# Block one's up- and down-projection: high weights times both parts of a row in one 512-column product

## The edit

For each weight tile the two products with `w_hi` become one product of 512 columns, whose moving operand is the high and the low part of the row side by side. It writes all of the bank: `w_hi*x_hi` in the first half and `w_hi*x_lo` in the second. `w_lo*x_hi` stays a product of 256 columns and is added into the first half. VectorE's `tensor_reduce` adds the halves. `hn_hi` and `hn_lo`, and `up_hi` and `up_lo`, become two parts of one tensor each. In the up-projection the relu reads VectorE's sum (semaphore `up_sum`) in place of the bank, and ScalarE writes the square twice, the second time rounded into `up_hi`, where VectorE had copied it. In the down-projection the sum is made ahead of the multiplication by the norm's factor.

```diff
--- before.py
+++ after.py
@@ -127,6 +127,7 @@
 
 FIRST_ROWS = 5
 VALUES_AT = 6
+UP_PITCH = FF2 * 2 + 4608 // T
 AHEAD = {"in_t": (3, 1), "up": (3, 1), "down": (2, 1), ("ffn1", 0): (2, 0), ("ffn2", 0): (2, 0), ("conv_in", 0): (2, 0),
          ("ffn1", 1): (2, 0), ("conv_in", 1): (2, 0), ("ffn2", 1): (3, 1),
          ("ffn2_out", 1): (2, 1)}
@@ -564,6 +565,7 @@
         self.source_lo = sem("source_lo")
         self.up_v = sem("up_v")
         self.up_lo = sem("up_lo")
+        self.up_sum = sem("up_sum")
 
 
 def kernel_program(nc, streams, consts, params, x_cm, ctx_cm, out_cm, blocks=(1, 2)):
@@ -589,15 +591,15 @@
                 for n in range(SLOTS)]
         w_hi = sb("w_hi", [P, SLOTS, SLOT_TILES * P], F32R)
         res = sb("res", [P, KT, 2 * T])
-        hn_hi = sb("hn_hi", [P, KT, 2 * T], F32R)
-        hn_lo = sb("hn_lo", [P, KT, 2 * T], F32R)
+        hn_both = sb("hn_both", [P, 2, KT, 2 * T], F32R)
+        hn_hi, hn_lo = hn_both[:, 0, :, :], hn_both[:, 1, :, :]
         hid = sb("hid", [P, FF2 * 2 * T])
         hid_at = free[0] - 4 * FF2 * 2 * T
         work_at = free[0]
         work = sb("work", [P, 14336])
 
-        up_hi = nc.alloc_sbuf_tensor_at("up_hi", [P, FF1, T], F32R, offset=hid_at)
-        up_lo = nc.alloc_sbuf_tensor_at("up_lo", [P, FF1, T], F32R, offset=work_at + 4 * 4608)
+        up_both = nc.alloc_sbuf_tensor_at("up_both", [P, 2, UP_PITCH, T], F32R, offset=hid_at)
+        up_hi, up_lo = up_both[:, 0, 0:FF1, :], up_both[:, 1, 0:FF1, :]
         hid_hi = nc.alloc_sbuf_tensor_at("hid_hi", [P, FF2, 2 * T], F32R, offset=hid_at)
         hid_lo_a = nc.alloc_sbuf_tensor_at("hid_lo_a", [P, FF2 - 2, 2 * T], F32R, offset=work_at + 4 * 4096)
         hid_lo_b = nc.alloc_sbuf_tensor_at("hid_lo_b", [P, 2, 2 * T], F32R, offset=work_at + 4 * 2048)
@@ -855,6 +857,36 @@
                 for k in order:
                     mm = high_passes(k)
             mm.then_inc(used[slot_of(lin, g, c)], 1)
+
+        def joined_product(pe, lin, g, c, wait_part, x_hi, x_both, start=True, stop=True, half=0):
+
+            wait_split(pe, lin, g, c)
+            slot, to = slot_of(lin, g, c), bank[2 * parity(lin, g) + half]
+            rows = lin.tiles[c]
+
+            def low_pass(k):
+                if g.at == 0:
+                    wait_part(0, k)
+                return pe.matmul(to[:, 0:T], w_lo[slot][:, k * P:(k + 1) * P], x_hi(k), start=False, stop=False)
+
+            def high_pass(k):
+                if g.at == 0:
+                    wait_part(1, k)
+                return pe.matmul(to.rearrange("p (u t) -> p u t", u=2), w_hi[:, slot, k * P:(k + 1) * P], x_both(k),
+                                 start=(start and k == 0), stop=(stop and k == rows - 1))
+
+            high_pass(0)
+            if g.at == 0:
+                low_pass(0)
+                for k in range(1, rows):
+                    low_pass(k)
+                    mm = high_pass(k)
+            else:
+                for k in range(rows):
+                    low_pass(k)
+                for k in range(1, rows):
+                    mm = high_pass(k)
+            mm.then_inc(used[slot], 1)
 
         def normed_hi(w):
             return lambda k: hn_hi[:, k, 0:w]
@@ -1545,9 +1577,9 @@
             lin, n = PLAN["up", l], 2 * l + 1
             for g in turns(pe, lin):
                 wait_banks(pe, lin, g)
-                split_product(pe, lin, g, 0, bank[2 * parity(lin, g)][:, 0:T],
-                              lambda part, k: pe.wait_ge((s.norm_hi, s.split_normed)[part], KT * n + k + 1),
-                              lambda k: hn_hi[:, k, T:2 * T], lambda k: hn_lo[:, k, T:2 * T], by_row=True)
+                joined_product(pe, lin, g, 0,
+                               lambda part, k: pe.wait_ge((s.norm_hi, s.split_normed)[part], KT * n + k + 1),
+                               lambda k: hn_hi[:, k, T:2 * T], lambda k: hn_both[:, :, k, T:2 * T])
                 if isinstance(g.m, int) and g.m == 1:
                     norm_pe(pe, n)
 
@@ -1664,10 +1696,10 @@
             for g in turns(pe, lin):
                 wait_banks(pe, lin, g)
                 for c in range(lin.cpg):
-                    split_product(pe, lin, g, c, bank[2 * parity(lin, g)][:, 0:T],
-                                  lambda part, k: pe.wait_ge(s.up_lo, FF1 * l + 8 * c + k + 1),
-                                  lambda k: up_hi[:, 8 * c + k, :], lambda k: up_lo[:, 8 * c + k, :],
-                                  start=(c == 0), stop=(c == lin.cpg - 1))
+                    joined_product(pe, lin, g, c,
+                                   lambda part, k: pe.wait_ge(s.up_lo, FF1 * l + 8 * c + k + 1),
+                                   lambda k: up_hi[:, 8 * c + k, :], lambda k: up_both[:, :, 8 * c + k, :],
+                                   start=(c == 0), stop=(c == lin.cpg - 1))
 
 
         def compress_row(act, l, which, lin, g, c):
@@ -1848,13 +1880,14 @@
             lin = PLAN["up", l]
             for g, prev in turns_behind(act, lin):
                 if prev is not None:
-                    wait_products(act, lin, prev)
+                    act.wait_ge(s.up_sum, prev.m + (FF1 * l + 1))
                     q = parity(lin, prev)
-                    act.activation(tmp2[:, q, 0:T], bank[2 * q][:, 0:T], ACT.Relu).then_inc(drained[q], 1)
+                    act.activation(tmp2[:, q, T:2 * T], tmp2[:, q, 0:T], ACT.Relu).then_inc(drained[q], 1)
                     act.drain()
                     if not (isinstance(prev.m, int) and prev.m < 2):
                         act.wait_ge(s.up_lo, prev.m + (FF1 * l - 1))
-                    act.activation(tmp3[:, q, 0:T], tmp2[:, q, 0:T], ACT.Square).then_inc(s.up_v, 1)
+                    act.activation(tmp3[:, q, 0:T], tmp2[:, q, T:2 * T], ACT.Square)
+                    act.activation(up_hi[:, prev.m, :], tmp2[:, q, T:2 * T], ACT.Square).then_inc(s.up_v, 1)
                 if g is not None:
                     splits_ahead(split_high, act, lin, g, PLAN["down", l])
                     if isinstance(g.m, int) and g.m == 3:
@@ -1923,8 +1956,10 @@
                 if l < DEPTH - 1 and g.m:
                     row_low(dve, 2 * l + 2, g.m - 1)
                 wait_products(dve, lin, g)
-                dve.tensor_tensor(tmp2[:, q, 0:T], bank[2 * q][:, 0:T], lnb[:, T:2 * T],
-                                  ALU.mult).then_inc(drained[q], 1)
+                dve.tensor_reduce(tmp2[:, q, 0:T], bank[2 * q].rearrange("p (u t) -> p t u", u=2), AX_X,
+                                  ALU.add).then_inc(drained[q], 1)
+                dve.drain()
+                dve.tensor_tensor(tmp2[:, q, 0:T], tmp2[:, q, 0:T], lnb[:, T:2 * T], ALU.mult)
                 dve.drain()
                 dve.tensor_tensor(res[:, g.m, 0:T], tmp2[:, q, 0:T], res[:, g.m, 0:T],
                                   ALU.add).then_inc(s.res_row, 1)
@@ -2072,13 +2107,16 @@
             out_dve(dve, l)
             lin = PLAN["up", l]
             for g, prev in turns_behind(dve, lin):
+                if prev is not None:
+                    q = parity(lin, prev)
+                    wait_products(dve, lin, prev)
+                    dve.tensor_reduce(tmp2[:, q, 0:T], bank[2 * q].rearrange("p (u t) -> p t u", u=2), AX_X,
+                                      ALU.add).then_inc(s.up_sum, 1)
                 if g is not None:
                     splits_ahead(split_low, dve, lin, g, PLAN["down", l])
                 if prev is not None:
                     q = parity(lin, prev)
                     dve.wait_ge(s.up_v, prev.m + (FF1 * l + 1))
-                    dve.tensor_copy(up_hi[:, prev.m, :], tmp3[:, q, 0:T])
-                    dve.drain()
                     dve.tensor_tensor(up_lo[:, prev.m, :], tmp3[:, q, 0:T], up_hi[:, prev.m, :].bitcast(F32),
                                       ALU.subtract).then_inc(s.up_lo, 1)
             last = l == DEPTH - 1
```

## The program it belongs to

```python
# block one, in each of two layers; T = 256 positions, D = 1024, D_FF = 4096
h = rmsnorm(x, norm2_g)              # 256 x 1024
u = relu(h @ w_up) ** 2              # 256 x 4096
x = x + u @ w_down                   # 256 x 1024
```

## The kernel as it stood

| what | value |
|---|---|
| time, median of 3 runs | 2816.7 us (2816.5 to 2818.31) |
| the profiled execution's own time | 2819.7 us |
| its span | 2817.5 us |
| TensorE matmul busy | 2736.7 us, 97% |
| VectorE busy | 1790.5 us, 64% |
| ScalarE busy | 1056.1 us, 37% |
| chain that ended last, on TensorE | 86% |
| mean granted TensorE clock | 0.993 |

### One profiled run, no edit

The page is one execution under the profiler, slowest core; times in us unless marked ns, Lnnn a source line. Parts: engine busy times, 40 slices in busy tenths (PEclk is TensorE's granted clock), DMA queues, the critical chain, the costliest instruction groups (busy, mean ns, idle before and its releaser), DMA issues.

```text
span 2817.5 us, 45112 instructions
## 1 busy us (share of the span) xinstructions
PE 2736.7 (97%) x16508; PEld 2331.2 (83%) x16508; DVE 1790.5 (64%) x3059; ACT 1056.1 (37%) x1667; POOL 192.0 (7%) x184
## 2 busy tenths in 40 slices
PE   8999999999999999999999999999999999899998
PEld 8669999589988888775777788888788888689998
DVE  8466666566675655597675665655765557757665
ACT  4355443456342221335344322222322213554443
POOL 1000000000000000032213000000000000134000
PEclk9999999999999999999999999999999999999999
DMA  5535554545534443322432244443344433244554
GB/s 202 207 110 193 180 182 159 197 147 184 180 135 149 141 140 132 109 71 70 138 127 67 90 142 149 141 142 127 135 141 147 139 127 125 79 128 158 170 178 157
DMA packets 118649, 401.16 MB, mean 142 GB/s; under 512 B 12928, under 2 KB 20992, under 8 KB 118144
## 3 DMA queue, kind: packets, MB, share of 16 engines
q1 hardware_dynamic: 115408, 392.48, 41.3%
q10 hardware_dynamic: 3120, 7.07, 0.7%
HBM read 398.45 MB, written 1.05 MB: 142 GB/s over the span
## 4 chain that ended last, share of the span: by engine, by line
PE 86%; DVE 5%; issue 4%; DMA 1%; ACT 1%; POOL 1%; DVEq 1%; ACTq 0%; POOLq 0%; SPq 0%
PE bank L839 24%; PE bank L846 24%; PE bank L843 24%; PE bank L1600 2%; DMA ring<-weights 1%; PE bank L2146 1%; PE bank L2505 1%; PE bank L2502 1%; PE bank L2499 1%; DVE work L2267 1%; DVE hn_lo L1072 1%; PE bank L937 1%; POOL w_lo L800 1%; PE bank L1329 1%; PE bank L2175 1%
## 5 line engine op out<-in xcount | busy, mean ns | idle before, releaser
L776 ACT ACTIVATE w_hi<-ring 128x1024 fp32r<-128x1024 f32 (+1 forms) x548 | 572.6, 1046 | 1192.3 <-DMA ring<-weights 1192.2
L800 DVE TENSOR_TENSOR w_lo<-ring,w_hi 128x1024 fp32r<-128x1024 f32 (+1 forms) x538 | 658.7, 1225 | 532.2 <-ACT w_hi L776 528.1
L843 PE MATMUL bank<-hn_hi,w_hi 128*128 128x256 f32 (+1 forms) x2880 | 905.4, 333 | 0.0
L846 PE MATMUL bank<-hn_lo,w_hi 128*128 128x256 f32 (+1 forms) x2880 | 905.1, 333 | 0.0
L843 PEld LDWEIGHTS bank<-hn_hi,w_hi 128*128 128x128 f32 x2880 | 548.5, 190 | 52.2
L846 PEld LDWEIGHTS bank<-hn_lo,w_hi 128*128 128x128 f32 x2880 | 548.5, 190 | 52.2
L839 PE MATMUL bank<-hn_hi,w_lo 128*128 128x256 f32 (+1 forms) x2880 | 577.3, 336 | 11.2 <-DVE w_lo L800 7.7
L839 PEld LDWEIGHTS bank<-hn_hi,w_lo 128*128 128x128 f32 x2880 | 458.4, 190 | 72.5 <-issue 11.1
L843 PE MATMUL bank<-hid_hi,w_hi 128*128 128x512 f32 (+1 forms) x704 | 248.7, 362 | 0.0
L846 PE MATMUL bank<-hid_lo_a,w_hi 128*128 128x512 f32 (+1 forms) x640 | 226.2, 362 | 0.0
L967 DVE SCALAR_TENSOR_TENSOR conds<-ring,con 128x1024 f32<-128x1024 f32 x106 | 130.9, 1235 | 48.3 <-DMA ring<-weights 31.1
(11 more groups left out here) (350 smaller groups left out, 3086.8 us busy)
## 6 DMA issues: line engine op xcount, KB each, us to landing
ring<-weights SPq DMA_DIRECT2D x694, 512.0 KB, 3.4
ring<-weights SPq DMA_DIRECT2D x32, 384.0 KB, 3.1
ring<-weights SPq DMA_DIRECT2D x32, 256.0 KB, 2.9
ring<-weights SPq DMA_DIRECT2D x28, 192.0 KB, 2.4
con<-consts ACTq DMA_DIRECT2D x1, 2063.0 KB, 9.6
con<-consts ACTq DMA_DIRECT2D x1, 1088.0 KB, 5.7
res<-ctx_cm ACTq DMA_DIRECT2D x1, 1024.0 KB, 7.9
con<-params ACTq DMA_DIRECT2D x1, 1024.0 KB, 10.4
```

Of the source, the lines that this page charges most:

```text
L776: act.activation(w_hi[:, slot, 0:w], ring[slot][:, 0:w], ACT.Copy).then_inc(s.w_hi, 1)
L800: eng.tensor_tensor(w_lo[slot][:, 0:w], ring[slot][:, 0:w], w_hi[:, slot, 0:w].bitcast(F32), ALU.subtract).then_inc(s.w_lo, 1)
L843: pe.matmul(dst, high, x_hi(k), start=False, stop=False)
L846: return pe.matmul(dst, high, x_lo(k), start=False, stop=(stop and k == order[-1]))
```

## Forecast, written ahead of the run

TensorE bounds both projections before; after, a ScalarE-VectorE circle bounds the up-projection. Each layer adds 47 us less about 3.5 us, two layers 2 x 43.5 = 87 us: 2816.7 + 87 = 2904 us, range 2882 to 2945 us.

## On the chip

Change in run time: +3.2%.

| | before | after |
|---|---|---|
| time, median | 2816.6 us (6 runs) | 2907.8 us (6 runs, 2904.4 to 2910.9) |
| ratio, 95% interval | | 1.0321 (1.0310 to 1.0331) |
| the profiled execution's own time | 2819.7 us | 2904.4 us |
| its span | 2817.5 us | 2902.6 us |
| TensorE matmul busy | 2736.7 us, 97% | 2742.5 us, 94% |

The account below looks back on a forecast made before the run.

Parts of the forecast that it names:

- TensorE's saving: Both projections: a weight tile falls from 0.359 to 0.345 us, 14 us at most over the 1,024 tiles.
- Length of the circle: Up-projection: sum, relu, squares, high split, low split and subtraction take about 4.5 us per row against TensorE's 2.76.
- Independent before: Kernel before: neither ScalarE nor VectorE needed the other's drain; ScalarE's turn waited for TensorE alone; no size given.
- What holds TensorE: Up-projection: TensorE gets one split slot per turn of the circle and starves, idle about 1.7 us in each row.
- Number of turns that count: Up-projection: two to three of 32 circles are saved; some 29 x (4.5 - 2.87) = 47 us more in each.
- The down-projection: Each down-projection stays bound by TensorE, with four slots a row and one sum, and gives back about 3.5 us.
- The clock: Up-projection: at half the granted clock a row's product takes 5.5 us, longer than the circle, up to 1 us a row.
- The other side: Sums and splits overlap after all, so TensorE's saving stands whole: 2803 us; chance of faster 0.04.

## Looking back

### Why the prediction was right, and where it missed

The prediction said 2904 us, slower, because the change closes a circle between VectorE and ScalarE that takes longer than TensorE's work on a row. The kernel took 2907.8 us against 2816.6, and the circle is the cause.

The kernel got slower because ScalarE's relu now waits for a new sum on VectorE, and this closes a tight circle. The relu waits for the sum, the high split stands behind the relu and the squares, the low split waits for the high split, and the next sum stands behind the low split. A turn of it takes 4.44 us, TensorE needs 2.77 us for a row, and TensorE can start one row per turn. That the circle is the cause, and not the work in it, was shown from three sides. With ScalarE's high split moved ahead of the relu, and all else left as changed, the kernel took 2814.9 us in place of 2907.8. With one square moved out of the circle it took 2890.3 us. And with the kernel before given only a copy of the bank on VectorE between product and relu, with no wide product at all, it took 2905.5 us, against 2818.4 us of the kernel before in the same session.

Point by point:

- **TensorE's saving.** The prediction said that a weight tile falls from 0.359 to 0.345 us, up to 14 us in all. With the down-projection changed alone a tile took 0.347 us and the kernel 2812.8 us against 2818.4 (1 to 7 us less by the interval). The mechanism holds. Of the forecast 3.5 us for each down-projection 2.8 us were there when it was changed alone.
- **Length of the circle.** It said about 4.5 us, added up from start to start of rows of before and a reduction elsewhere in the kernel. It measured 4.44 us. Adding starts and not durations matters: the durations of one turn's seven links, 0.68 + 0.42 + 0.42 + 0.40 + 1.04 + 1.23 + 0.42 us, make 4.61 us, more than the 4.48 us that the turn took with its hand-overs, since neighbours on one engine overlap by up to 0.1 us.
- **Independent before.** It said that before the change neither engine needed the other's drain. That is not so: in the kernel before, VectorE's high and low part of a row wait for ScalarE's square, and ScalarE's square waits for VectorE's low part of two rows earlier. This looser circle had two rows of slack, and ScalarE never waited for VectorE in it. What the change adds is a wait for VectorE's sum of the same row.
- **What holds TensorE.** It said that TensorE gets one split slot per turn and starves. TensorE does start one row per turn, but what it waits for is the relu, which frees a bank (40.7 us in 29 waits in the second up-projection). In the turn read from the trace, the row's low split had ended 1.5 us before the row started. Bank and slot both come once per turn, so the forecast did not suffer from this.
- **Number of turns that count.** It said 29 of 32 and 47 us more in each up-projection. They grew by 44.0 and 43.1 us. The term was 3 to 4 us too large. The shorter turn is 29 x 0.06 = 1.7 us of that; the rest is the count, as 44.0 and 43.1 us are 28 and 27.5 turns of 4.44 - 2.87 = 1.57 us. Why it is not 29 was not tried.
- **The down-projection.** This is the step that missed most: it was to give back 3.5 us in each layer under the whole change, and it gave back 0.7 and 0.3 us. In the changed kernel the low split of its third slot stands behind the circle's last turn, and TensorE waits for it once, 1.7 and 2.0 us. With the down-projection changed alone there is no such wait. Once fed, its matmuls are nearly as quick as forecast (78.31 us busy for 448 of them in a window of the first one, 0.350 us a tile). The two misses cancel, and that is luck: the up-projections grew by 87 us in place of 94, the down-projections gave back 1 us in place of 7, and the sum is 86.0 us in the stages of the trace where 87 us was forecast.
- **The clock.** It allowed for the granted clock to fall to half while TensorE idles in every row, and set the range's upper end by it. TensorE was busy for 67.86 of 98 us in the window of the second up-projection, and the granted clock was 1.00 there, as it was over the whole first up-projection (218 to 350 us). That did not happen. The Trainium skill, page "TensorE: Matmul & The Clock Gate", section "HAM oscillation — how this bites in real kernels", describes a kernel in which a wait for DMA, longer than the matmuls of a pass, brings the low level back in every pass. The 1.4 us per row in which TensorE stood still here, 40.7 us in 29 waits, did not. In the up-projections the granted clock did fall once, at the head of the second: 0.79 from 660 to 668 us, behind a wait of 3.0 us. The kernel before has the like there, 0.65 from 618 to 622 us behind a wait of 2.4 us.
- **The other side.** The way to 2803 us was that sums and splits overlap after all. They do not as the change was written. Made to overlap by a new order of ScalarE's turn the kernel reached 2814.9 us, not 2803: the rows ran at the forecast 2.77 us, but the up-projections as a whole were not shorter than before, since TensorE's wait at the head of the stage grew from 2.4 to 5.0 us in the second layer, and in the first the granted clock was 0.79 over 8 us where it had been 1.00; and the down-projections gave 2.8 us each.

The search for the cause follows what the Trainium skill says on the page "Perfetto Trace Analysis", section "Optimization Strategy": find the gaps of the engine that should be busy and the instruction whose semaphore ends them. Here the trace agrees. TensorE's gap of 40.7 us points at ScalarE's relu, the relu's wait points at VectorE's sum, and VectorE's wait at ScalarE again. It is where the trail comes back to an engine it has passed that the limit shows.

### What to carry to other kernels

Before an operation is moved from one in-order engine to another, write down both engines' turns in program order and look for a path that comes back to its start one row later; its length is a lower bound on the row, however idle each engine is. VectorE and ScalarE were each idle for half of the up-projection here, and the loss was 91 us for a saving that could be 14 us at most. If the circle is closed, look at which of its links only stand there by order: independent work such as the high split can go ahead of the wait, and 2907.8 us become 2814.9 us with nothing removed. That still gains nothing over the change in the down-projection alone, where no circle was closed and the kernel took 2812.8 us.

### What the runs showed of the hardware

- A matmul of 256 fp32r columns with a fresh weight tile started every 0.1197 us and one of 512 every 0.2258 us, both at the full granted clock. The 256 columns more take 0.1061 us, so 0.0136 us of each matmul do not go by its width, and that is all that joining two products saves. The Trainium skill, page "TensorE: Matmul & The Clock Gate", section "Wait — 56ns, not 53.3ns?", has a fixed cost of about 2.5 ns for each matmul in back-to-back matmuls. By that figure the change could have saved 1,024 x 0.0025 = 2.6 us, an estimate. The measurement decides: in the trace 2 x 2.8 = 5.6 us were saved by the 512 tiles of the down-projections alone.
- The granted clock of TensorE stayed at 1.00 through rows of 4.4 us with 1.4 us of standing still in each. Behind single waits of 2.4, 3.0 and 5.0 us it was 0.65 over 4 us, 0.79 over 8 us and 0.79 over 8 us (the second up-projection before, after, and with the high split moved ahead). Over the 8 us behind a wait of 1.6 us, in the first up-projection before, it was 1.00. The length of the wait alone does not decide it: behind the wait of 2.0 us in the second down-projection of the changed kernel the clock was 1.00 (789 to 797 us), and behind one of 1.8 us at the same place in the kernel with the copy it was 0.62 over 4 us.
- The relu took 0.383 us when it read the bank and 0.416 us when it read SBUF. VectorE's copy of 256 columns from the bank took 0.42 us, the cast of 256 columns from SBUF 0.29 us, and the reduction of 512 columns from the bank 0.68 us.
